# Score products over two planes of keys and queries, output weights split earlier, expert rows turned mid-block

**Trace summary.** How to read it: one execution, slowest core, us unless ns; L and a number is a source line. 1 busy time by engine, 2 the same in 40 slices (tenths; PEclk the granted TensorE clock), 3 DMA queues, 4 the chain that set the end, 5 groups by cost and what they waited for, 6 DMA issues and landing times. The chain is left out here.

```text
span 2835.9 us, 38892 instructions
## 1 busy us (share of the span) xinstructions
PE 2344.2 (83%) x11447; PEld 1891.9 (67%) x11448; DVE 1582.7 (56%) x1911; ACT 1204.2 (42%) x1650; POOL 1165.1 (41%) x1104
## 2 busy tenths in 40 slices
PE   6789949989699999987399960999999999999930
PEld 2358836667588888876388850777878777777720
DVE  1221136665287787888622233575565577676739
ACT  1422236654144444444211111555555556465624
POOL 1533321111165555566322215345343546345535
PEclk9889979999899999988699975999999999999965
DMA  8959933345744546521333315576585777877738
GB/s 300 353 213 347 365 145 137 140 149 205 245 149 151 185 143 214 164 64 45 99 119 134 132 60 156 181 271 255 211 291 220 274 274 282 305 267 257 294 142 354
DMA packets 313981, 587.95 MB, mean 207 GB/s; under 512 B 21632, under 2 KB 144632, under 8 KB 310411
## 3 DMA queue, kind: packets, MB, share of 16 engines
q1 hardware_dynamic: 267354, 415.51, 42.6%
q0 software_dynamic: 37296, 137.46, 12.9%
q10 hardware_dynamic: 9216, 33.56, 2.9%
HBM read 447.99 MB, written 138.46 MB: 207 GB/s over the span
## 5 line engine op out<-in xcount | busy, mean ns | idle before, releaser
L2186 DVE TENSOR_TENSOR e_w_lo<-e_raw,e_w_hi 128x2048 fp32r<-128x2048 f32 x128 | 375.8, 2973 | 117.3 <-ACT e_w_hi L2125 108.7
L2125 ACT ACTIVATE e_w_hi<-e_raw 128x2048 fp32r<-128x2048 f32 x192 | 357.2, 1908 | 150.1 <-issue 86.6
L2093 POOL TENSOR_TENSOR e_w_lo<-e_raw,e_w_hi 128x2048 fp32r<-128x2048 f32 x64 | 329.5, 5169 | 141.8 <-ACT e_w_hi L2125 134.4
L1587 PE MATMUL fill_ps<-h_slice,fill_w 128*128 128x512 f32 x864 | 224.9, 408 | 0.0
L2271 PE MATMUL e_gate_ps<-e_w_hi,e_x_hi 128*128 128x512 f32 x384 | 160.9, 419 | 40.8 <-DVE e_x_lo L2203 39.6
L1587 PEld LDWEIGHTS fill_ps<-h_slice,fill_w 128*128 128x128 f32 x864 | 160.7, 194 | 30.4
L1521 PE MATMUL h_bank<-qf_mid,kf_mid 128*128 128x128 f32 x768 | 153.5, 282 | 22.8 <-DVE score L1410 19.3
L1311 POOL TENSOR_TENSOR kf_mid<-kf_mid,pf 128x256 f32<-128x256 f32 x80 | 84.3, 1053 | 196.4 <-PE h_bank L1521 167.5
L2271 PE MATMUL e_up_ps<-e_w_hi,e_x_hi 128*128 128x512 f32 x384 | 157.5, 410 | 0.0
L2271 PE MATMUL e_up_ps<-e_w_lo,e_x_hi 128*128 128x512 f32 x384 | 156.0, 406 | 0.0
L2271 PE MATMUL e_up_ps<-e_w_hi,e_x_lo 128*128 128x512 f32 x384 | 155.7, 406 | 0.0
(11 more groups left out here) (375 smaller groups left out, 5541.7 us busy)
## 6 DMA issues: line engine op xcount, KB each, us to landing
e_raw<-in_expert_w_gate SPq DMA_DIRECT2D x128, 512.0 KB, 6.6
e_raw<-in_expert_w_up SPq DMA_DIRECT2D x128, 512.0 KB, 8.0
e_raw<-in_expert_w_down SPq DMA_DIRECT2D x64, 1024.0 KB, 6.5
h_slice<-hh SPq DMA_DIRECT2D x80, 512.0 KB, 6.1
fill_w<-w SPq DMA_DIRECT2D x36, 1024.0 KB, 5.8
ada<-in_ada_w SPq DMA_DIRECT2D x12, 2048.0 KB, 13.7
ybuf<-e_y ACTq DMA_DIRECT2D x48, 512.0 KB, 6.7
hh<-h_st POOLq DMA_DIRECT2D x32, 512.0 KB, 6.6
```

Of the source, the lines that this page charges most:

```text
L1587: mm = pe.matmul(fill_ps[u % 2][:], f_w[u % 3][:, k, a, :], hs[:, k, b, :], start=(k == 0 and term == 0), stop=(k == KD - 1 and term == 2))
L2093: pool.tensor_tensor(w_lo[p][:], raw[p][:], w_hi[p][:].bitcast(F32), ALU.subtract).then_inc(lo_done[p], 1)
L2125: nc.scalar.activation(w_hi[p][:], raw[p][:], ACT.Copy).then_inc(hi_done[p], 1)
L2186: dve.tensor_tensor(w_lo[p][:], raw[p][:], w_hi[p][:].bitcast(F32), ALU.subtract).then_inc(lo_done[p], 1)
```

**Starting point.**

| | before |
|---|---|
| median of 3 runs | 2839.56 us (2836.2 to 2841.27) |
| profiled execution, its own time | 2837.49 us |
| its span | 2835.9 us |
| TensorE matmul busy | 2344.2 us (83%) |
| VectorE busy | 1582.7 us (56%) |
| ScalarE busy | 1204.2 us (42%) |
| GpSimd busy | 1165.1 us (41%) |
| bytes moved | 587.95 MB, mean 207 GB/s |
| mean granted TensorE clock | 0.90 |

**Computes.**

```python
def hgrn2_direction(q, v, f_logit, lb, reverse):
    f = lb + (1.0 - lb) * jax.nn.sigmoid(f_logit)
    log_f = jnp.log(f)
    k = 1.0 - f
    ...
# per chunk (qc, kc, vc, lf) and head, 64 channels each:
    b = jnp.cumsum(lf, axis=2)
    inter = jnp.einsum('bhtd,bhde->bhte', qc * jnp.exp(b), state)
    decay = jnp.exp(jnp.where(incl, b[:, :, :, None, :] - b[:, :, None, :, :], -jnp.inf))
    scores = jnp.einsum('bhtd,bhsd,bhtsd->bhts', qc, kc, decay)
    intra = jnp.einsum('bhts,bhse->bhte', scores, vc)
...
hg = hgrn2_direction(qh, vh, heads(f_fwd), lbh, False) + hgrn2_direction(qh, vh, heads(f_bwd), lbh, True)
hg = rms_norm(hg, norm_hgrn_w) * jax.nn.silu(heads(g))
merged = jnp.concatenate([lru, hg.reshape(bsz, seq, D_HGRN)], axis=-1)
x = x + g_mix * (merged @ w_out)
...
# experts: blocks of 128 rows x_buf (gathered tokens), one expert each
def expert_block(args):
    xb, e = args
    return (jax.nn.silu(xb @ w_gate[e]) * (xb @ w_up[e])) @ w_down[e]
```

**Modification.**

- Keys and queries of both directions share one tile of two planes, [128, 2, 4, 128]: plane 0 holds what a level's product and multiplication use, plane 1 what the level copies. The product of a level is one matmul per head with the head's 64 channels as its rows, for both directions at once; its two heads go to two banks. Before, it was one matmul per direction, with 128 rows, for both heads at once, and the queries carried zeros in the other head's half. Both have 8 matmuls with 128 moving columns per level and chunk.
- The block decays of both directions are one tile and one multiplication per level.
- `w_out` is scaled and split in chunks 1 to 8 of `mix_chunks`, 128 rows in each, stored to `wo2`, and loaded in chunk 12 into tiles that the fill no longer needs. `phase_output` starts without this work.
- The 32 zero stores go from GpSimd's queue in `mix_lru_inputs` to SyncE's in `mix_chunks`, two per chunk.
- In the experts, TensorE turns the rows of w+1 after half of the gate and up products of w; the split rows have two buffers, and ScalarE and VectorE split them ahead of the gate's activation and product.

```diff
-            pool.memset(zeros[:], 0.0).then_inc(zero_set, 1)
-            pool.wait_ge(zero_set, 1)
...
-                    pool.dma_start(t["ybuf"][(SURE + u) * P:(SURE + u + 1) * P, :].rearrange("p (h n) -> p h n", h=2),
-                                   zeros[:].unsqueeze(1).to_broadcast([P, 2, BANK])).then_inc(zero_out, 16)
...
-        BY_HEAD = [P, 2, CT, P]
-        first = [sb(f"{n}_first", BY_HEAD if n[0] == "q" else W) for n in ("qf", "kf", "qb", "kb")]
-        mid = [[sb(f"{n}_mid{i}", BY_HEAD if n[0] == "q" else W) for i in range(2)] for n in ("qf", "kf", "qb", "kb")]
+        TWO, PLANE = [P, 2, CT, P], CT * P
+        keys_at = [sb(f"keys{i}", TWO) for i in ("_first", 0, 1, "_end")]
+        queries_at = [sb(f"queries{i}", TWO) for i in ("_first", 0, 1, "_end")]
+        gates_in = [sb(f"b_gates{i}", TWO) for i in range(2)]
...
+        blocks = [sb(f"blocks{l}", [P, 2, CT, P >> l]) for l in range(1, LEVELS + 1)]
...
+        def walk(tile, start, *dims):
+
+            whole = tile[:]
+            return bass.AP(tensor=whole.tensor, offset=whole.offset + start, ap=[list(whole.ap[0]), *[list(d) for d in dims]])
+
+        def splits(l):
+
+            return (0, 1) if l < LEVELS - 1 else (None,)
+
+        def source(tile, l, bit, kept):
+
+
+            if bit is None:
+                return walk(tile, kept * PLANE, (P, CT), (1 << l, 2), (1, 1 << l))
+            return walk(tile, kept * PLANE + (bit << (l + 1)), (4 << l, PLANE >> (l + 2)), (1 << l, 2), (1, 1 << l))
+
+        def target(tile, l, bit, kept):
+
+
+            flip = kept if bit is None else kept ^ bit
+            step = (1 << l) + (-PLANE if flip else PLANE)
+            if bit is None:
+                return walk(tile, flip * PLANE, (P, CT), (step, 2), (1, 1 << l))
+            return walk(tile, flip * PLANE + (bit << (l + 1)), (4 << l, PLANE >> (l + 2)), (step, 2), (1, 1 << l))
+
+        def factors(r, l, bit, queries):
+
+            size = PLANE >> l
+            start, step = (size + 1, -size - 1) if queries else (1, size - 1)
+            tile = gates_in[r] if l == 0 else blocks[l - 1]
+            if bit is None:
+                return walk(tile, start, (2, CT), (step, 2), (0, 1 << l))
+            return walk(tile, start + 2 * bit, (4, PLANE >> (l + 2)), (step, 2), (0, 1 << l))
+
+        def raise_used(eng, tiles, r, l, queries):
+
+            for bit in splits(l):
+                last = eng.tensor_tensor(target(at_level(tiles, l + 1), l, bit, 0), source(at_level(tiles, l), l, bit, 0),
+                                         factors(r, l, bit, queries), ALU.mult)
             return last
...
+                    if 2 <= n <= KD + 1:
+                        q.wait_ge(wo_lo, n - 1)
+                        q.dma_start(t["wo2"][n - 2], wo_part[:].bitcast(F32)).then_inc(wo_out, 16)
+                    if 1 <= n <= KD:
+                        q.dma_start(wo_raw[:].rearrange("p h n -> p (h n)"), t["w_out"][0, (n - 1) * P:n * P, :]).then_inc(wo_raw_in, 16)
...
+                    if n == 0:
+                        q.wait_ge(zero_set, 1)
+                    for u in range(2 * n, 2 * n + 2):
+                        q.dma_start(t["ybuf"][(SURE + u) * P:(SURE + u + 1) * P, :].rearrange("p (h n) -> p h n", h=2),
+                                    zeros[:].unsqueeze(1).to_broadcast([P, 2, BANK])).then_inc(zero_out, 16)
+                    if n == FILLED:
+                        q.wait_ge(f_mm, UNITS)
+                        q.wait_ge(wo_out, 16 * KD)
+                        for k in range(KD):
+                            dst = hs[:, 2 * k:2 * k + 2, :, :] if k < CT else f_w[k - CT][:].rearrange(
+                                "p k a n -> p (k a n)").rearrange("p (h a n) -> p h a n", h=2, a=2)
+                            q.dma_start(dst.bitcast(F32), t["wo2"][k]).then_inc(g["wo_in"][k], 16)
...
                     for l in range(LEVELS):
-                        pf, pb = whole(f[:] if l == 0 else PF[l - 1][:]), whole(b[:] if l == 0 else PB[l - 1][:])
                         target_free(pool, n, l)
                         pool.wait_ge(up_p, n * LEVELS + l)
-                        pool.tensor_tensor(halves(arr(KF, l + 1)[:], l)[:, :, 0, :], halves(arr(KF, l)[:], l)[:, :, 0, :],
-                                           bcast_inner(pf[:, :, 1], 1 << l), ALU.mult)
-                        if l < LEVELS - 1:
-                            pool.tensor_tensor(halves(arr(KB, l + 1)[:], l)[:, :, 1, :], halves(arr(KB, l)[:], l)[:, :, 1, :],
-                                               bcast_inner(pb[:, :, 0], 1 << l), ALU.mult)
-                            pool.tensor_tensor(PB[l][:].rearrange("p j n -> p (j n)"), pb[:, :, 0], pb[:, :, 1], ALU.mult)
-                        elif not is_first(n):
+                        raise_used(pool, keys_at, r, l, False)
+                        if l == LEVELS - 1 and not is_first(n):
                             pool.wait_ge(st, n * 2)
-                        ins = pool.tensor_tensor(PF[l][:].rearrange("p j n -> p (j n)"), pf[:, :, 0], pf[:, :, 1], ALU.mult)
+                        pb = pairs_of(r, l)
+                        ins = pool.tensor_tensor(blocks[l][:].rearrange("p d j n -> p (d j n)"), pb[:, :, 0], pb[:, :, 1], ALU.mult)
...
-                        for x, h in ((QF, 0), (KF, 1), (QB, 1), (KB, 0)):
-                            if x == KB and l == LEVELS - 1:
-                                continue
-                            if x in (QF, QB) and l < LEVELS - 1:
-                                nc.scalar.activation(both_heads(x, l + 1, 1 << l)[:, :, :, h, :],
-                                                     both_heads(x, l, 1 << l)[:, :, :, h, :], ACT.Copy)
-                                continue
-                            last = raise_level(lambda dst, src, at: nc.scalar.activation(dst, src, ACT.Copy), x, l, h)
+                        for tiles in (queries_at, keys_at):
+                            for bit in splits(l):
+                                last = nc.scalar.activation(target(at_level(tiles, l + 1), l, bit, 1),
+                                                            source(at_level(tiles, l), l, bit, 1), ACT.Copy)
                         last.then_inc(up_a, 1)
+                        if l == 4 and 1 <= n <= KD:
+                            act.wait_ge(wo_scaled, n)
+                            act.wait_ge(wo_out, 16 * (n - 1))
+                            nc.scalar.activation(wo_part[:, :, 0, :], wo_raw[:], ACT.Copy).then_inc(wo_hi, 1)
...
-                    for x, gate in ((QF, "ff"), (QB, "fb")):
-                        for half, at in enumerate(HALVES):
-                            last = dve.tensor_tensor(first[x][at, half, :, :], inp["q"][r][at, :, :], inp[gate][r][at, :, :],
-                                                     ALU.mult)
+                    for d in range(2):
+                        last = dve.tensor_tensor(walk(queries_at[0], PLANE - d * PLANE, (2, PLANE // 2), (1 + PLANE if d else 1 - PLANE, 2)),
+                                                 walk(inp["q"][r], 0, (2, PLANE // 2), (1, 2)),
+                                                 walk(gates_in[r], d * PLANE, (2, PLANE // 2), (1, 2)), ALU.mult)
                     last.then_inc(init_v, 1)
...
-                        if l < LEVELS - 1:
-                            dve.tensor_tensor(both_heads(QF, l + 1, 1 << l)[:, :, :, 1, :], both_heads(QF, l, 1 << l)[:, :, :, 1, :],
-                                              twice(pf[:, :, 0], 1 << l), ALU.mult)
-                            dve.tensor_tensor(both_heads(QB, l + 1, 1 << l)[:, :, :, 0, :], both_heads(QB, l, 1 << l)[:, :, :, 0, :],
-                                              twice(pb[:, :, 1], 1 << l), ALU.mult).then_inc(up_v, 1)
-                        else:
-                            raise_level(lambda dst, src, at: dve.tensor_tensor(
-                                dst, src, bcast_inner(pf[at, :, 0], 1 << l), ALU.mult), QF, l, 1)
-                            raise_level(lambda dst, src, at: dve.tensor_tensor(
-                                dst, src, bcast_inner(pb[at, :, 1], 1 << l), ALU.mult), QB, l, 0).then_inc(up_v, 1)
+                        raise_used(dve, queries_at, r, l, True).then_inc(up_v, 1)
                         take(n, r, l - 1)
+                        if 1 <= n <= KD:
+                            k = n - 1
+                            at = (V_NORM_LRU + k) if k < CT else (V_NORM_HG + k - CT)
+                            if l == 2:
+                                dve.wait_ge(wo_raw_in, 16 * n)
+                                dve.scalar_tensor_tensor(out=wo_raw[:], in0=wo_raw[:], scalar=g["cols"][:, at:at + 1],
+                                                         in1=g["gates"][:, 0, :].rearrange("p (h n) -> p h n", h=2),
+                                                         op0=ALU.mult, op1=ALU.mult).then_inc(wo_scaled, 1)
```

(100 more changed lines are left out.)

48 lines of the change are left out of this document (23 added, 25 removed).

**Outcome.** Faster: a run takes 3.3% less time than it did.

The changed kernel takes 2743.41 us (median of 3 runs, 2742.26 to 2751.64) against 2839.56 us before: ratio 0.9672, 95% interval 0.9639 to 0.9704, so 96 us less. A second set of the same kernel, taken later with the kernel before beside it, gave 2746.06 us against 2834.86 us, ratio 0.9704 (0.9666 to 0.9741).

The account below looks back on a forecast made before the run. TensorE was taken to set the pace of the chunk loop while there is fill. Savings of 50 + 16 + 24 + 8 + 34 = 132 us from 2839.6 gave 2707, stated as 2705 us, range 2650 to 2785.

Parts of the forecast that it names:

- the score matmuls: Chunk loop: 64-row score matmuls run side by side in pairs, saving 75 us over twelve chunks with fill, 50 counted.
- half: Chunk loop: side-by-side pairs take 6.3 us off the 12.6 us of score matmuls per chunk with fill.
- My price for no overlap: Chunk loop: if pairs don't overlap, 75 us stay and the kernel ends near 2757 us; chance four in ten.
- The feared cost: Chunk loop: exposed weight loads or drains at changes to fill double 12.6 us per chunk, ending at 2909 us; slower 0.05.
- The loop's sum: Chunk loop: 50 us saved in chunks with fill and 16 us in the four without, 4 us each.
- In the chunk loop DMA has room: Chunk loop: DMA was said to have room there, after the zero stores leave the first projections; no size given.
- Output weights: Output phase: moving load, scaling and split of the output weights away saves 24 us; barrier, row load and its split stay.
- The added vector work fits under the fill: Chunk loop: the vector work added for the output weights fits under the fill; no cost counted.
- The tail of the first projections: End of the first projections: without the zero stores the tail shrinks by 8 us.
- Experts: Experts: TensorE waits 35.9 us for split rows; with rows turned earlier nearly all goes, 34 us.

**Why the prediction was right, and where it missed.**

The prediction said 2705 us, range 2650 to 2785; measured were 2743.4 us. Direction and range held. Of 132 us that it counted, 96 came.

**Main cause: the score matmuls, right.** It said that TensorE sets the pace of the chunks with fill, and that matmuls on alternating halves of the rows might run side by side. Of the 96 us, 68 came in the chunk loop, and the overlap carries them: eight score matmuls take 1.09 us instead of 1.71, and with the same matmuls merely ordered head by head they take 1.64 us, the stage takes 604.2 us (604.7 before the change, 536.5 after), and the kernel takes 2809.1 us. The Trainium skill's sentence on parallel tiles (TensorEngine Tiling (Array Packing), Key Properties) came out true; "half" was my own reading, and the rows say six tenths for a level. My price for no overlap, 2757 us, was 52 us too low, as the terms below were too large. The feared cost of changing between the 64-row matmuls and the fill is there, but small: about 0.1 us each way, not a doubling.

**The loop's sum, right by two errors that nearly cancel.** I counted 66 us, 50 with fill and 16 without. Measured are 44 over ten intervals with fill, 8 before the first merge, and 17 over the last five. I had given the chunks without fill nothing of the overlap, only shorter vector work. But with the matmuls ordered head by head these five intervals take 138.8 us, against 140.5 before and 123.8 in the changed kernel: the overlap pays there too. And there is a wait that I didn't foresee: eight loads of split output weights stand in SyncE's queue ahead of a later chunk's gates, and TensorE stood still for 15.0 us. With the loads spread over four chunks this chunk took 27.5 instead of 39.5 us and the five intervals 117.4, so 23 us would have been there without the burst. "In the chunk loop DMA has room" was true of the mean (share 0.43 in the loop before, 0.66 after) and wrong of this moment, where DMA was full for 25 us.

**Output weights, right, with a cost left out.** 24 us were counted for taking load, scaling and split out of the way; from the last merge to the first output product it is 14.8 us instead of 41.8, 27 us less. "The added vector work fits under the fill" holds but for two chunks: VectorE waited 8.3 and 7.1 us for its piece of `w_out`, and they took 39.5 and 37.3 us where the others with fill took 33 to 35. They are the two pieces that SyncE issues after it has loaded `h_slice` anew; that this order is the cause wasn't tried.

**The tail of the first projections, wrong and small.** I expected 8 us from taking the zero stores away; the tail went from 27.0 to 26.2 us, with the DMA share there down from 0.68 to 0.46. Its last pieces pass one by one through load, two splits and store, as the engines' waits for each other show, so they hardly need bandwidth. That latency sets the tail was only read from the traces, not tried.

**Experts: the step that failed.** "Turned earlier, nearly all goes, 34 us": the phase lost 10.4 us. The wait for the split rows did go, 39.6 to 3.7 us over the phase, but 20 us more of waiting for the gate's product and 12.9 us behind it came in its place. With the product put ahead of the rows again, the rows' wait came back at 40.2 us and the phase took 960.6 us. The waits named the last item on VectorE's list, not what made the list late. That was work of VectorE held up by GpSimd's subtractions: the two early weight splits, 2.3 us each, took 8.8 us for the pair when GpSimd was making its own low parts, and the copy of the rows' high part, 0.43 us, took up to 4.3. In the kernel before it was so as well: 27 of 128 weight splits were stretched there, 25 in the changed kernel. With GpSimd's subtraction halved, which leaves out needed work and is no repair, none of them was stretched, the phase took 891.0 us instead of 946.9, and the kernel 2690.4 us. I had taken the wait's name for its cause. The 12 us that the part does bring need the order on ScalarE and VectorE: with TensorE's earlier turn alone the phase took 960.6 us. That order also has a price: eight of the 49 row copies fall behind a GpSimd subtraction (28 us of VectorE's time), and none does when the product is put first again. Why it still brings 12 us isn't settled.

**The rest.** Stages that the diff does not speed up took 10.6 us more. Nearly 5 of them are in the products of the first projections: 181.0 to 181.7 us in all seven traces of the changed kernel and its variants, 176.6 in the one trace of before. It is not the clock nor a wait: at a granted clock of 1.00, 96 of these matmuls in a row take 21.76 us before and 22.40 in every other trace, evenly through the stage. The diff also allocates `h_slice`, which these matmuls read, in another place; no run tests whether that is the cause, and it stays open.

**What to carry to other kernels.**

Where a product has 64 rows for each of two independent parts, alternate the row halves and let neighbours write different banks (the runs changed both at once, so keep both); check the pitch of the matmuls in the trace, as the order alone decided 59 us between the first and the last merged chunk here. A wait that names a small instruction may belong to whatever stands in front of it on the same engine: compare that engine's durations by minimum and maximum before moving the named one. And work moved into a loop with spare bandwidth should go in small pieces, behind the loads that the next turn needs.

**What the runs showed of the hardware that I had not expected.**

- Eight 64-row matmuls on alternating halves of the rows, as four pairs, take 1.09 us to the next fill, against 1.64 us when the same ones run half by half, and 1.71 us for eight with 128 rows. Inside a level the overlap is whole: the 16 records start in couples 0.112 us apart, where single records were 0.113 us apart before.
- The change between these and 128-row fill costs about 0.1 us each way, whatever the order: a level with ten records of fill behind it, from start to start, takes 4.10 us before, 4.14 head by head and 3.59 in the changed kernel (medians of 18 each), and the fill's part of it 2.40 us before and 2.50 in both others.
- VectorE's subtraction doesn't slow down beside GpSimd's, it waits for its end. In one window of the changed kernel VectorE's pair of weight splits began at 2110.77, 0.16 us after a GpSimd subtraction, which ended at 2115.21; the pair, 2.29 us each when alone, ended at 2119.56. Each of the 25 stretched splits of this trace ends 2.15 to 2.16 us after the end of a GpSimd subtraction; in six cases another one of GpSimd's began right there, and VectorE went first. It holds the other way round as well: the 23 GpSimd subtractions that begin while VectorE's is under way take 5.3 to 6.7 us instead of 4.6. The wait is recorded as duration of the instruction, not as idle time before it. The Trainium skill, SBUF — State Buffer, in the section SBUF: two separate sides, calls the pair of ports that the two engines share an exclusive lock held for a whole instruction; the trace agrees.
- Short waits of TensorE cost more than their length: with 37 us of waits gone from the expert phase, its busy time for the same 4032 matmuls fell by a further 18 us, and the mean granted clock rose from 0.98 to 0.99. Between the first and the last window the changed kernel's granted clock falls from 1.00 to 0.50 (2.4 to 1.2 GHz) seven times, each time just after TensorE had waited 1.4 to 2.4 us for the gate's product; with GpSimd's subtraction halved it falls once, after its only such wait (1.4 us).
